# Linear attention in tiles of 512 tokens, with the two head pairs interleaved, in a two-layer backbone on eight cores

**Profiler page.** How to read it: one execution, slowest core, us unless ns; L and a number is a source line. 1 busy time by engine, 2 the same in 40 slices (tenths; PEclk the granted TensorE clock), 3 DMA queues, 4 the chain that set the end, 5 groups by cost and what they waited for, 6 DMA issues and landing times.

```text
span 1750.0 us, 20998 instructions; the slowest of 8 cores (1736.6 to 1750.0 us)
## 1 busy us (share of the span) xinstructions
PE 1218.8 (70%) x7648; PEld 658.6 (38%) x7648; DVE 987.3 (56%) x1357; ACT 651.6 (37%) x1045; POOL 137.2 (8%) x186
## 2 busy tenths in 40 slices
PE   0332398659478477689779938927928738999994
PEld 0111294334334343244334428404514424444441
DVE  5986927854542544489885723984164073225555
ACT  2344323444553544033222543344463453222222
POOL 3910010200000000200000000000000000000000
PEclk9655589879656656799898968968955855999997
DMA  9494397682010000536356969301310100129314
GB/s 164 75 165 98 79 194 132 78 121 34 1 28 1 5 21 14 61 69 136 68 84 138 222 152 111 68 9 55 42 31 7 25 25 1 19 37 214 57 48 145
DMA packets 171124, 132.68 MB, mean 76 GB/s; under 512 B 52432, under 2 KB 145168, under 8 KB 170768
## 3 DMA queue, kind: packets, MB, share of 16 engines
q1 hardware_dynamic: 84464, 90.34, 20.8%
q0 software_dynamic: 86560, 41.00, 20.6%
HBM read 132.76 MB, written 39.55 MB: 98 GB/s over the span
## 4 chain that ended last, share of the span: by engine, by line
PE 55%; DVE 24%; ACT 11%; issue 6%; DMA 2%; POOL 1%; SPq 1%; ACTq 0%; DVEq 0%; POOLq 0%
PE ps L1530 10%; PE ps L1143 6%; PE ps L1590 5%; PE ps L1532 5%; PE ps L994 4%; PE ps L1272 3%; PE ps L1472 3%; PE ps L1471 3%; PE ps L1284 3%; DVE CS L1357 2%; ACT hT L710 2%; PE ps L1222 2%; PE ps L1451 2%; DVE p L820 2%; PE ps L692 1%
## 5 line engine op out<-in xcount | busy, mean ns | idle before, releaser
L1530 PE MATMUL ps<-hT,wbf 128*128 128x512 bf16 x1024 | 258.2, 398 | 25.3 <-DMA wbf<-w_in 9.1
L1545 ACT ACTIVATE sg<-ps 128x512 f32<-128x512 f32 x128 | 76.4, 597 | 280.1 <-PE ps L1532 267.9
L1530 PEld LDWEIGHTS ps<-hT,wbf 128*128 128x128 bf16 x1024 | 101.2, 101 | 161.4 <-issue 57.0
L1357 DVE TENSOR_TENSOR_SCAN CS<-maskc,LSP 128x2048 f32<-128x2048 bf16 x8 | 35.4, 4421 | 158.2 <-ACT LSP L1335 158.2
L1590 PE MATMUL ps<-mg,wbf 128*128 128x512 bf16 x512 | 115.2, 387 | 6.6 <-DVE mg L1564 4.7
L1143 PE MATMUL ps<-hT,wbf 128*128 128x512 bf16 x512 | 111.0, 379 | 1.8 <-issue 1.8
L455 POOL DMA_DIRECT2D wbf<-w_in x42 | 37.0, 885 | 854.8 <-PE ps L1532 347.6
L1559 DVE TENSOR_TENSOR mg<-sg,ps 128x512 bf16<-128x512 f32 x64 | 43.8, 686 | 106.7 <-ACT sg L1545 105.3
L1513 DVE SCALAR_TENSOR_TENSOR ors<-ps,vecs,ors 128x512 f32<-128x512 f32 x32 | 24.0, 751 | 112.3 <-ACT ors L1493 112.3
L941 PE MATMUL ps<-GTc,bbb 64*16 64x240 bf16 x256 | 46.0, 341 | 54.0 <-DVE GTc L822 48.0
L1563 DVE TENSOR_TENSOR tAb<-sg,ps 128x512 f32<-128x512 f32 x64 | 43.9, 686 | 64.5 <-ACT sg L1545 63.0
(11 more groups left out here) (226 smaller groups left out, 2297.8 us busy)
## 6 DMA issues: line engine op xcount, KB each, us to landing
wbf<-w_in POOLq DMA_DIRECT2D x32, 512.0 KB, 9.8
wbf<-w_mod POOLq DMA_DIRECT2D x24, 512.0 KB, 19.0
xt<-x SPq DMA_DIRECT2D x4, 2048.0 KB, 25.6
tb_gt<-GTc SPq DMA_DIRECT2D x16, 512.0 KB, 4.0
tb_bt<-stg SPq DMA_DIRECT2D x32, 256.0 KB, 3.5
Bt<-tb_bt SPq DMA_DIRECT2D x2, 4096.0 KB, 17.8
GT<-tb_gt SPq DMA_DIRECT2D x16, 512.0 KB, 5.1
xo<-x SPq DMA_DIRECT2D x4, 2048.0 KB, 22.6
```

The lines of the kernel that those rows point to most:

```text
L1357: s_lgv.inc(v.tensor_tensor_scan(cs, maskc[:], ls, 0.0, ALU.mult, ALU.add), l, c, d, "cs")
L1530: pe.i.matmul(b1[:], wm[:, kt, oc2 * 128:(oc2 + 1) * 128], hTs(kt, tt * 512, 512), start=(kt == 0), stop=(kt == 7))
L1545: s_ma.inc(act.i.activation(SG[q % 2][:], PS[(q % 2) * 2][:], AF.Sigmoid), l, part, b, oc2, tt)
```

**Timings so far.**

| | us |
|---|---|
| median of 3 runs | 1754.51 (1750.48 to 1758.91) |
| the profiled execution, slowest core's time | 1751.02 |
| its span on core 5, the slowest | 1750.0 |
| the other cores' spans | 1736.6 to 1747.8 |
| attention of layer 0 and layer 1 on core 5 | 259.9 and 259.8 |
| TensorE busy, VectorE busy, ScalarE busy | 1218.8, 987.3, 651.6 |

**Computes.**

```
q = q_in * 64**-0.5 ; k, v = k_in, v_in              # 4 heads, key width 64, value width 128
g = log_sigmoid(g_low @ wg_up[d] + bg[d]) / 16       # for each of two directions d
b = cumsum(g) inside a chunk
o = (causal (q*exp(b)) (k*exp(-b))^T) v + (q*exp(b)) state
state = exp(b_last) * state + (k*exp(b_last-b))^T v   # chunk after chunk
y_b = rmsnorm_per_head(o_forward + o_backward) * silu(gate)
```

**Modification.** The whole of the attention is rewritten into two kinds of pieces. `pe_a`, `act_a` and `dve_a` (generators) make q, k, v, the decays and KET for one tile of 512 tokens after the other; their buffers LSP and CS shrink to 512 columns, QF and KF are gone, and VectorE multiplies q and k straight out of PSUM. The factor 0.125 of q enters as the bias ln 0.125 of an Exp. `pe_st`, `act_st` and `dve_st` are one state step for both directions. The first pair's four tiles run alone. Then each of the 16 quarter pieces of the second pair's tiles is followed by one state step of the first pair. The second pair's 16 state steps are put into the first pair's eight output items, two in each. The second pair's outputs run alone. In an item the mean's matmul of item i-1 now comes behind the scores of item i+1. VT, QE, KE, KET, SH, TOT, EBL and EBF exist once per pair; banks 0 to 3 hold q and k in turn, bank 4 the gate logits, bank 5 v and the transposes, banks 6 and 7 the states. SyncE's and GpSimd's programs are as before, but for the constants. Cut to its core (functions that it replaces are above; `act_st`, `act_out` and the bank waits of the scores and sums are left out):

```diff
+    def pe_a(l, c):
...
+        for tt in range(NTT):
+            j = c * NTT + tt
+            qb = (j % 2) * 2
...
+                p = before(c, tt, 1)
+                pe.wait_ge(s_lga, l, p[0], 1, p[1], "sp")
+            logits(0, tt)
...
+            proj("q", tt, qb)
+            pe.wait_ge(s_lga, l, c, 0, tt, "sp")
+            logits(1, tt)
...
+            proj("k", tt, qb + 1)
+            yield
...
+            vpair(tt * 4)
+            yield
+            pe.wait_ge(s_qe, l, c, "v", tt * 4 + 1)
+            vpair(tt * 4 + 2)
+            yield
+            if tt >= 1:
+                pe.wait_ge(s_qe, l, c, "v", tt * 4 + 3)
+                ktrans(tt - 1)
+            yield
+        pe.wait_ge(s_kte, l, c, NTT - 2)
+        ktrans(NTT - 1)
+    def act_a(l, c):
...
+            for d in range(2):
...
+                s_lga.inc(act.on(a.activation(ls[d][:], PS[4][:], AF.Exp, bias=nbg[:, d * 2 + c: d * 2 + c + 1], scale=-1.0), s_lgm, l, c, d, tt), l, c, d, tt, "sp")
+            for d in range(2):
+                s_lga.inc(act.on(a.activation(ls[d][:], ls[d][:], AF.Ln, bias=ones_f[:, 0:1], scale=1.0), s_lga, l, c, d, tt, "sp"), l, c, d, tt, "ln")
+            yield
+            s_qe.inc(act.on(a.copy(VT[c][:, tt * 1024:tt * 1024 + 512], PS[5][:]), s_qm, l, c, "v", tt * 4 + 1), l, c, "v", tt * 4 + 1)
+            yield
+            s_qe.inc(act.on(a.copy(VT[c][:, tt * 1024 + 512:(tt + 1) * 1024], PS[5][:]), s_qm, l, c, "v", tt * 4 + 3), l, c, "v", tt * 4 + 3)
+            for d in range(2):
+                s_lga.inc(act.on(a.activation(ls[d][:], CS[d][:], AF.Exp, bias=lnq[:, 0:1], scale=-1.0 / 16.0), s_lgv, l, c, d, tt, "cs"), l, c, d, tt, "e1")
+            yield
+            for d in range(2):
+                act.wait_ge(s_lga, l, c, d, tt, "e1")
+                s_lga.inc(act.on(a.activation(CS[d][:], CS[d][:], AF.Exp, scale=1.0 / 16.0), s_lgv, l, c, d, tt, "tot"), l, c, d, tt, "e2")
+            yield
+    def dve_a(l, c):
...
+                s_lgv.inc(v.tensor_tensor_scan(ci, maskc[:], li, 0.0, ALU.mult, ALU.add), l, c, d, tt, "cs")
...
+            yield
+            dve.wait_ge(s_qm, l, c, "q", tt)
+            for d in range(2):
+                s_lgv.inc(dve.on(v.tensor_tensor(QE[c][d][:, t0:t0 + 512], PS[qb][:], ls[d][:], ALU.mult), s_lga, l, c, d, tt, "e1"), l, c, d, tt, "QE")
+            yield
+            dve.wait_ge(s_qm, l, c, "k", tt)
+            for d in range(2):
+                s_lgv.inc(dve.on(v.tensor_tensor(KE[c][d][:, t0:t0 + 512], PS[qb + 1][:], CS[d][:], ALU.mult), s_lga, l, c, d, tt, "e2"), l, c, d, tt, "KE")
+            yield
+            if tt >= 1:
+                ktevac(tt - 1)
+            yield
+        ktevac(NTT - 1)
+    def pe_st(l, c, k):
...
+                pe.wait_ge(s_sv, l, c, "T", k - 2, 1)
...
+            pe.wait_ge(s_sv, l, c, "T", k - 1, 1)
...
     def pe_out(l, c):
...
+        scores(0)
+        for i in range(NI):
+            if c == 0:
+                pe_st(l, 1, 2 * i)
+            if i + 1 < NI:
+                scores(i + 1)
+            if i >= 1:
+                norm(i - 1)
+            if c == 0:
+                pe_st(l, 1, 2 * i + 1)
+            sums(i)
+        norm(NI - 1)
...
     def dve_out(l, c):
...
         masks(0)
+        for i in range(NI):
+            if i + 1 < NI:
                 masks(i + 1)
+            if c == 0:
+                dve_st(l, 1, 2 * i)
+            if i >= 1:
+                scaled(i - 1)
+            if c == 0:
+                dve_st(l, 1, 2 * i + 1)
+        scaled(NI - 1)
+
+    def pe_gla(l):
+        pe_gla_in(l)
+        drain(pe_a(l, 0))
+        second = pe_a(l, 1)
+        for k in range(NT):
+            step(second)
+            pe_st(l, 0, k)
+        drain(second)
+        pe_out(l, 0)
+        pe_out(l, 1)
```

More of the change, by code:

```diff
@@ L1342, in dve_prep @@
[L1342 to L1383, removed]
@@ new lines, in st_bank @@
+    def st_bank(c, k):
+        return 6 + k % 2 if c == 0 else 7
+    def pe_st(l, c, k):
+        b = st_bank(c, k)
+        if c == 0:
+            if k < 2:
+                pe.wait_ge(s_la, l, 3, 2 + k)
+            else:
+                pe.wait_ge(s_sv, l, c, "T", k - 2, 1)
+        elif k == 0:
+            pe.wait_ge(s_sv, l, 0, "T", NT - 1, 1)
+        else:
+            pe.wait_ge(s_sv, l, c, "T", k - 1, 1)
+        for d in range(2):
+            n = k if d == 0 else NT - 1 - k
+            pe.wait_ge(s_kte, l, c, n // 4)
+            pe.wait_ge(s_qe, l, c, "v", n // 2 * 2 + 1)
+            o = (n // 4) * 1024 + d * 512 + (n % 4) * 128
+            for h2 in range(2):
+                mm = pe.i.matmul(PS[b][h2 * 64:(h2 + 1) * 64, d * 128:(d + 1) * 128], KET[c][:, o + h2 * 64:o + (h2 + 1) * 64],
+                                 VT[c][:, n * 256 + h2 * 128: n * 256 + (h2 + 1) * 128], start=True, stop=True)
+        s_sm.inc(mm, l, c, k)
@@ L1434, in pe_out, with on_bank @@
+    ITEMS = [(h2, tt) for h2 in range(2) for tt in range(NTT)]
+    NI = len(ITEMS)
+    def on_bank(c, i):
+        return 6 + i % 2 if c == 1 else 6
     def pe_out(l, c):
-        items = [(h2, tt) for h2 in range(2) for tt in range(NTT)]
         def scores(i):
-            h2, tt = items[i]
+            h2, tt = ITEMS[i]
             for half in range(2):
@@ new lines, in dve_out, with act_gla @@
+        scaled(NI - 1)
[9 more added lines that the diff above has]
+        pe_out(l, 1)
+    def act_gla(l):
+        act_gla_in(l)
+        act.wait_ge(s_nbg, l)
+        drain(act_a(l, 0))
+        second = act_a(l, 1)
+        for k in range(NT):
+            step(second)
+            act_st(l, 0, k)
+        act_st(l, 0, NT)
+        drain(second)
+        act_out(l, 0)
+        act_out(l, 1)
@@ L1517, in build, with dve_gla @@
+    def dve_gla(l):
+        dve_gla_in(l)
+        drain(dve_a(l, 0))
+        second = dve_a(l, 1)
+        for k in range(NT):
+            step(second)
+            dve_st(l, 0, k)
+        drain(second)
+        dve_out(l, 0)
+        dve_out(l, 1)
     MERGE = [(part, b, oc2, tt) for part in range(2) for b in range(4) for oc2 in range(2) for tt in range(NTT)]
@@ L1721, in prog_pe @@
             pe_glu(l)
-            pe_gla_in(l)
-            for c in range(2):
-                pe_qkv(l, c)
-                pe_prep(l, c)
-                pe_state(l, c)
-                pe_out(l, c)
+            pe_gla(l)
             pe_merge(l)
@@ L1755, in prog_act @@
             act_glu(l)
[L1756 to L1761 removed]
+            act_gla(l)
             act_merge(l)
@@ L1787, in prog_dve @@
             dve_glu(l)
-            dve_gla_in(l)
-            for c in range(2):
-                dve_prep(l, c)
-                dve_state(l, c)
-                dve_out(l, c)
+            dve_gla(l)
             dve_merge(l)
```

370 lines of the change are left out of this document (192 added, 178 removed).

**Forecast.** Stretches limited by different engines were taken to stand end to end. Terms 7.0 + 45.4 + 67.8 + 60.2 + 48.2 made 228.6 us a layer against 259.8; 1754.5 - 62.4 gave 1692 us, range 1652 to 1726.

**After the run.** New time over old: 0.9509, so faster.

The changed kernel takes 1666.35 us (median of 5 runs) against 1751.44 for the kernel before, measured beside it: a ratio of 0.9509, with a 95% interval of 0.9490 to 0.9528. That is 85.1 us less; 62.4 were forecast. The profiled execution took 1666.35 us as well, with a span of 1665.3 on core 5. Some executions, one of these five and two of the four with twelve more selects among them, had one die at a lower granted clock and took several per cent longer; all ratios here are those of the other executions.

What follows compares the result with a forecast made beforehand.

Steps and rivals of the forecast that it cites:

- the ring: First pair's tiles alone: Exp, logits, k, two halves of v each with a copy, then Exps; 10.1 us a tile.
- Second pair's tiles: Tiles run beside 16 state steps: 16.2 us each, four 64.8, plus 3.0 for a cold start, 67.8 in all.
- the clock term: Second pair's projections: 16.2 us a tile taken over 15.0 warm, plus 3.0 for first q and k cold after idle.
- e2: Second pair's tiles: a tile's last two Exps on ScalarE, before KE; forecast behind a state's SH and Sx, ending at 13.1 us.
- Items beside states: First pair's output items after the first, each holding two state steps of the second pair: 7.0 us each.
- First item: First pair's first output item: second state step waits for an update held by the GEXT load; 10.0 us.
- Second pair's items: Second pair's outputs alone: 5.0 us an item against 5.91, without the wait for the square; stretch taken as 48.2.
- overlap between pairs: Whole attention: what the change can win, one pair's work running beside the other's; 31.2 us less per layer forecast in all.
- Outputs at full clock: Rival, both pairs' outputs: nearly gapless TensorE rises to clock 1.00, 1.4 us less per item alone; 1651 us, 12%.
- Cold tiles: Rival, second pair's tiles: k and v always at half clock, 16.2 us more a layer; 1724 us, 14%.
- States not hidden in the items: Rival, first pair's outputs: square, root and state steps line up on ScalarE, item 8.1 not 7.0; 1710 us, 8%.
- Slower than before: Rival: small gaps hold TensorE at 1.2 GHz through both pairs' tiles, 6.0 us more a layer than before; 1767 us, 5%.

**Why the prediction was right, and where its numbers were off.**

The measured 1666.35 is inside the range, and the forecast of 1692 is on the right side and 25.7 us too high. On core 5, 14.2 of these lie in the two attentions and 7.7 in the start of the kernel; 3.1 are the base that was subtracted from (1754.5, where 1751.4 was measured beside the changed kernel). Step by step, in layer 1 and with the same boundaries:

| stretch of a layer | forecast | measured |
|---|---|---|
| to the second pair's first Exp | 52.4 | 52.7 |
| to the first scores (67.8 + 1.2) | 69.0 | 65.5 |
| to the first pair's last mean (10.0 + 49.0 + 0.9 for the square) | 59.9 | 56.5 |
| to the merge (the rest of 228.6) | 47.3 | 46.5 |
| sum | 228.6 | 221.2 |

- **First pair's tiles: right.** 10.2 us a tile against 10.1, 13.0 over the handover against 10.1 + 3.0. The run with v in a bank of its own supports the ring that the forecast wrote down: without one of its copies and handovers (0.7 us) the tile is 0.9 us shorter.
- **Second pair's tiles: the mechanism right, the clock term too dear.** Forecast 16.2 a tile and 3.0 for a cold start. Measured 17.4 for the first (1.8 less than 19.2: in the handover only q ran cold, 3.47 us against 1.83, and k warm), 14.8 for the second (1.4 less: never cold in what the chain follows), 16.3, and 17.0 to the first scores (0.4 less than 16.2 + 1.2). The forecast's Exp of e2 behind SH is in the chain, and the run that moved it got 4.7 us a layer back. The Trainium skill, page "TensorE: Matmul & The Clock Gate", section on a second failure mode by PSUM-queue cycling, says that short idles between groups of matmuls make the clock swing. The trace agrees that it does (1.83 and 3.52 us for the same eight matmuls), but the mean of the stretch is 0.84, so the tile was near the warm end of the bounds. The forecast's own row had a swing in it: behind 3.75 us of idle time the eight matmuls of L941 took 1.56 us, while eight of the same line took 0.98 at a granted clock of 1.00 behind an idle piece of 2.21 us:

```profile
816.13 0.98 PE L941 MATMUL ps<-GTc,bbb 64*16 64x240 bf16 x8 [2.21 <-DVE GTc L822]
```

- **Items beside states: right, 6.82 against 7.0,** with TensorE waiting 1.02 us for the state update (about 1.1 forecast).
- **First item: the wait taken for the longest was not.** From first scores to first square it was 8.5 against 10.0. The forecast let the update wait for GEXT until 6.0 us behind the first scores, and priced that wait from the load's 3.6 us. The changed kernel, with the first scores at 1303.82:

```profile
1304.53 2.54 DVE L1590 TENSOR_TENSOR Pm<-ps,mask 128x512 bf16<-128x512 f32 x4
1306.98 0.36 DVE L1433 TENSOR_SCALAR EBF<-EBL,flags_sb 128x16 f32<-128x16 f32 x2
1307.59 0.49 DVE L1448 TENSOR_TENSOR Tst<-ps,gext 128x128 f32<-128x128 f32 x2 [0.24 <-DVE EBF L1433]
1308.22 0.42 PE L1425 MATMUL ps<-VT,KET 128*64 128x128 bf16 x4 [2.05 <-DVE Tst L1448]
```

  GEXT was issued from 1304.43 on and had landed by 1307.06, when ScalarE copies its second half. What released the update was VectorE's own order: four masks and EBF stand ahead of it. So it was in layer 0 on all eight cores; in layer 1 it was so on four, and on cores 0, 1, 4 and 6 the load came last. TensorE idled 2.05 us where the forecast had 3.6. This is the same fault, masks ahead of an update, as in the later items.
- **Second pair's items: right.** 4.83 against 5.0, at a granted clock of 0.50. The sum of this stretch was loose: seven scores and means at 0.96 + 0.5 are 10.2 and not 9.6, and the terms as written, with the last wait, make 49.3 and not 48.2, so that a part of the closeness (46.5 measured for 47.3) is luck.
- **Not in the sum: the start of the kernel.** The forecast said "nothing on GpSimd's queue" and looked there for weights only. The change makes 4 selects into the mask and not 16, and these stood ahead of TensorE's first work: 2.0 us. The rest of the 7.7 us by which the first attention starts earlier on core 5 is put down to scatter: before, its start lay between 403.5 and 415.9 us on the eight cores, after between 399.2 and 406.7, and no run explains more than the 2.0.
- **What the prediction had wrong is why it wins.** It opened with "overlap between pairs", and costed the two interleavings as the body of the change. The runs show that these bring next to nothing together (222.2 a layer without both, 221.5 with). The gain is overlap within a pair, the next tile's projections beside this tile's decays (22.7 us), and the mean's matmul behind the next scores (13.1 alone). The sum was near because each stretch was followed as a chain; it was not compared with the same chain without the interleaving, which the numbers in hand allowed: by its own terms 16 states beside four tiles cost the tiles 4 x (16.2 - 10.1) = 24.4 us, where alone they take 17.8.
- **The rivals.** Outputs at full clock fell: 0.50 in both pairs, at every item. Its price was a little high: in the run with dense matmuls, an item at 1.00 was 2.0 us shorter than at 0.50, of which the added matmuls make 1.87 - 1.02 = 0.85, so 1.1 for the item itself against 1.4; the faster item waits 0.44 us for the square, which the price left out. The Trainium skill, the same page, section "Why this matters for your kernels", tells to keep TensorE continuously busy for the full clock; here TensorE was busy 51.16 of 58.30 us in that run's layer 1 and stayed at 0.50, so the trace does not agree, and for these outputs the measurement decides. Cold tiles fell (0.84). States not hidden in the items fell (6.82, not 8.1). Slower than before fell at its condition: the first pair's tiles ran at 1.00.

**What to carry to other kernels.**

Before two stages are interleaved, cost the same edit without the interleaving: here tiles of 512 tokens and one matmul moved behind the next item's scores did nearly all of it. Look then for a wait of the engine that sets the pace inside the ring: the same states inside the same items were worth 1 us a layer with a wait of 1 us per item, and 7 without it. That is no promise: the states beside the tiles brought 1 us a layer even after the edits. Look in the merged order of each engine for work of one stage that stands ahead of a short step for which another engine waits (masks ahead of a state update, SH and Sx ahead of an Exp); moving such lines, and one PSUM bank, brought 32 us more with the same work.

**What the hardware showed beyond the expectations.**

- The granted clock does not follow the busy share alone. TensorE at 43.59 of 52.6 us busy had a mean of 0.69, at 51.16 of 58.30 it had 0.50, in the same code of two layers of one run. Busy time itself grows when the clock is low, so the plainer case is the merge: 3.68 of 8.0 us busy at 1.00.
- In the sums, a 128-column matmul with its weight load takes 0.22 us at 0.50. In the items at 1.00 of the run with dense matmuls it takes 0.16, the forecast's 0.155, so it gains less than the factor of two in the clock.
- A select on GpSimd costs 0.25 us for 128 columns (2.98 us for twelve). Twelve of them ahead of the first matmul delayed it from 35.42 to 37.49 us, so 2.1 of their 3.0 us.
